# The first two column tiles of each mix stage interleaved chunk by chunk, and two mLSTM sums placed one output tile later

**Profiler page.** One profiled execution on the slowest core, in us unless ns is written; L12 is line 12 of the kernel. 1 busy time (PEld: TensorE's weight loads), 2 busy tenths in 40 slices (PEclk: granted clock), 3 DMA queues, 4 the chain that ended last, 5 costly groups with the idle time before them and its releaser, 6 DMA issues.

```text
span 2329.5 us, 34313 instructions
## 1 busy us (share of the span) xinstructions
PE 2219.6 (95%) x13230; PEld 1696.6 (73%) x13230; DVE 1318.3 (57%) x2361; ACT 1001.6 (43%) x1770; POOL 156.2 (7%) x112
## 2 busy tenths in 40 slices
PE   6999999998998999899999899999999998999999
PEld 4877784543786444378887699888788886798887
DVE  4724774111676311277738567777777646667776
ACT  3532341110554111264444655644554436556453
POOL 1000150000000000000044000000000152000000
PEclk9999999999999999999999999999999999999999
DMA  9966469999816999956635244566466444154662
GB/s 357 331 227 252 163 261 420 421 422 415 298 73 276 397 422 421 388 157 190 210 117 179 73 145 164 176 190 190 148 203 191 159 141 151 66 189 136 196 190 92
DMA packets 323394, 535.70 MB, mean 230 GB/s; under 512 B 16254, under 2 KB 204352, under 8 KB 298688
## 3 DMA queue, kind: packets, MB, share of 16 engines
q1 hardware_dynamic: 322316, 532.61, 63.9%
q10 hardware_dynamic: 948, 1.28, 0.2%
HBM read 532.81 MB, written 1.05 MB: 229 GB/s over the span
## 4 chain that ended last, share of the span: by engine, by line
PE 79%; DVE 7%; DMA 6%; ACT 3%; SPq 2%; issue 1%; POOL 1%; POOLq 0%; DVEq 0%; ACTq 0%
PE bank L704 15%; PE bank L1020 13%; PE bank L1196 10%; PE yacc L1058 10%; PE bank L1025 7%; DMA wring<-in_moe_w_up 4%; PE bank L688 2%; PE bank L1361 2%; PE yacc L721 2%; PE yacc L912 2%; PE bank L1441 1%; PE bank L775 1%; PE bank L869 1%; PE bank L739 1%; PE bank L1138 1%
## 5 line engine op out<-in xcount | busy, mean ns | idle before, releaser
L1609 ACT ACTIVATE arena<-bank 128x256 f32<-128x256 f32 (+4 forms) x374 | 143.9, 408 | 530.0 <-PE bank L704 116.0
L1020 PE MATMUL bank<-h_split,w_hi 128*128 128x512 f32 x1408 | 352.4, 392 | 0.0
L2666 DVE TENSOR_TENSOR w_lo<-wring,w_hi 128x1024 fp32r<-128x1024 f32 x264 | 307.5, 1218 | 3.4 <-ACT w_hi L1910 3.4
L1910 ACT ACTIVATE w_hi<-wring 128x1024 fp32r<-128x1024 f32 x264 | 277.5, 1055 | 53.4 <-PE yacc L1058 49.7
L1020 PEld LDWEIGHTS bank<-h_split,w_hi 128*128 128x128 f32 x1408 | 258.6, 189 | 51.4
L3318 POOL TENSOR_TENSOR wx_lo<-wring,wx_hi 128x1024 fp32r<-128x1024 f32 x42 | 107.9, 2571 | 1526.5 <-ACT wx_hi L1648 1526.5
L1025 PEld LDWEIGHTS bank<-h_split,w_lo 128*128 128x128 f32 x1408 | 192.8, 189 | 19.8 <-issue 4.0
L1025 PE MATMUL bank<-h_split,w_lo 128*128 128x256 f32 x1408 | 200.3, 284 | 3.6 <-ACT h_split L1822 3.6
L1196 PE MATMUL bank<-wring,arena 128*64 128x512 f32 x768 | 170.8, 599 | 10.3 <-DMA wring<-in_moe_w_up 8.1
L1196 PE MATMUL bank<-arena 128*64 128x512 f32 x672 | 168.8, 594 | 6.7 <-DMA expert_half<-in_moe_w_gate 2.5
L1922 ACT ACTIVATE H<-bank 128x256 f32<-128x256 f32 x176 | 67.2, 382 | 250.0 <-PE bank L1025 250.0
(11 more groups left out here) (449 smaller groups left out, 3986.7 us busy)
## 6 DMA issues: line engine op xcount, KB each, us to landing
wring<-in_ffn_w_in SPq DMA_DIRECT2D x176, 512.0 KB
wring<-in_w_ada SPq DMA_DIRECT2D x24, 2048.0 KB
wring<-in_ffn_w_out SPq DMA_DIRECT2D x88, 512.0 KB
wring<-in_w_in SPq DMA_DIRECT2D x20, 2048.0 KB
wring<-in_moe_w_down SPq DMA_DIRECT2D x32, 1024.0 KB, 23.9
wring<-in_moe_w_gate SPq DMA_DIRECT2D x32, 1024.0 KB, 19.2
wring<-in_moe_w_up SPq DMA_DIRECT2D x32, 1024.0 KB, 22.1
arena<-in_moe_w_gate SPq DMA_DIRECT2D x28, 1024.0 KB, 14.9
```

What stands on the lines that cost most here:

```text
L1020: return mm(b[:, :], r(w_hi[:, j % 2, g, c * HB:(c + 1) * HB]), r(h_split[:, c, :, :].rearrange("p a t -> p (a t)")), start=start, stop=st ...
L1609: ins = f(dst, bank_of(name)[0:dst.shape[0], 0:T] if src is None else src, func, **kw)
L1910: f(w_hi[:, j % 2, part, :].bitcast(F32R), wring[:, u % WSLOTS, part * DC * HB:(part + 1) * DC * HB], ACT.Copy).then_inc(w_hi_ready[part], 1)
L2666: tt(w_lo[:, j % 2, part, :].bitcast(F32R), wring[:, (u0 + j) % WSLOTS, part * DC * HB:(part + 1) * DC * HB], w_hi[:, j % 2, part, :], ALU ...
```

**Timings so far.**

- time, median of 3: 2338.24 us
- time of the profiled execution: 2331.28 us
- its span: 2329.5 us
- TensorE (PE) busy: 2219.6 us, 95%
- VectorE (DVE) busy: 1318.3 us, 57%
- ScalarE (ACT) busy: 1001.6 us, 43%
- GpSimd (POOL) busy: 156.2 us, 7%
- TensorE's share of the chain that ended last: 79%
- L704 (tile products of the split weights) in that chain: 15% of the span
- mean granted TensorE clock: 0.985

**Reference program.**

```python
def mlstm_layer(h, w_in, ..., gn_g, skip, w_out):
    ...
    hh = mlstm_chunkwise(q, k, v, log_i, log_f)          # 4 heads of 512 features, 256 tokens
    mu = hh.mean(-1, keepdims=True)
    var = jnp.square(hh - mu).mean(-1, keepdims=True)
    hh = (hh - mu) * lax.rsqrt(var + LN_EPS)
    hh = hh.transpose(0, 2, 1, 3).reshape(B, S, MLSTM_INNER).astype(h.dtype) * gn_g
    hh = (hh + skip * xc) * jax.nn.silu(z)
    return hh @ w_out

def second_block(x, ...):
    for l in range(DEPTH):                               # 2 layers
        x = x + FFN_RESID * swiglu_ffn(rms_norm(x, ffn1_norm[l]), ffn1_w_in[l], ffn1_w_out[l])
        h = rms_norm(x, mix_norm[l])
        uv, c_q, c_kv, k_rope, z, xbc, dt_raw, gates = jnp.split(h @ w_in[l], IN_OFFSETS, axis=-1)
        ...
```

**Change tried.** In each mix stage a new function makes the first two tiles together. For each chunk of x it issues, for both tiles, the product with the high and with the low weight; the products with the low part of x follow, tile by tile. Tiles from the third on are made as before. The sums of the last mLSTM head are issued one output tile later each. The other engines' programs are unchanged.

```diff
+            def first_products(phase, hi, lo):
+
+                first, tiles = split[phase]
+                n = tiles[0][2]
+                banks = [fill(tiles[q][0]) for q in range(2)]
+                for k in range(n):
+                    pe.wait_ge(x_hi_ready.sem, x_hi_ready.upto("pe"))
+                    for q, b in enumerate(banks):
+                        for w in range(2):
+                            if k == 0:
+                                pe.wait_ge((wt_hi_ready, wt_lo_ready)[w], first + q + 1)
+                            mm(b[:, 0:T], part_tile(w, phase, q)[:, k, :].bitcast(F32R), hi[:, k, :].bitcast(F32R),
+                               start=(k + w == 0), stop=False)
+                for q, b in enumerate(banks):
+                    for k in range(n):
+                        if q == 0:
+                            pe.wait_ge(x_lo_ready.sem, x_lo_ready.upto("pe"))
+                        last = mm(b[:, 0:T], part_tile(0, phase, q)[:, k, :].bitcast(F32R), lo[:, k, :].bitcast(F32R),
+                                  start=False, stop=(k == n - 1))
+                    filled(tiles[q][0], last)
+
...
             head_out(0, 0, 2)
             mlstm_num(NH - 1)
             head_out(0, 2)
-            head_out(1, 0, 1)
+            head_out(1, 0, 2)
             mlstm_mean(NH - 1)
-            head_out(1, 1, 3)
+            head_out(1, 2)
             mlstm_var(NH - 1)
-            head_out(1, 3)
             head_out(2)
             head_out(3)
...
                 weights(f"{t}cq", wait=False)
-                for m in range(QR // P):
-                    part_product(f"mix{l}", m, x_hi, x_lo, m == 0)
+                first_products(f"mix{l}", x_hi, x_lo)
+                for m in range(2, QR // P):
+                    part_product(f"mix{l}", m, x_hi, x_lo)
                 split_by(f"mix{l}", 2)
```

**Predicted.** The prediction took TensorE to lead the chain of waits in both the mix stages and the mLSTM stretch. Its sum was 2 x 6.5 - 0.7 = +12.3 us, giving 2350 us, range 2340 to 2357.

**Effect.** Slower: a run takes 0.58% more time than it did.

The changed kernel took 2349.61 us (median of 5 runs, 2346.83 to 2350.48) where the kernel before took 2338.01 us (median of 5, 2331.01 to 2338.74): a ratio of 1.0058, 95% interval 1.0042 to 1.0073. It is slower by about 11.6 us.

The account below looks back on a forecast made before the run.

Parts of the forecast that it names:

- The main cause: Mix stages: TensorE stops after three products until both parts of the second tile's weights are ready, 45 products from 1197.5 us.
- the first two tiles end about 5 us later: Mix stage: the first two tiles, which ended near 1199.9 us, end near 1203 at full clock, near 1205 with slower clock.
- the copy and the low part of the third tile: Mix stage: the third tile's weights wait for the first tile's buffer, so copy and split come exposed, 1.1 + 2.4 us.
- the term of 6.5 us: Each of the two mix stages: 6.5 us lost through the late first two tiles and the third tile's exposed weights.
- the mLSTM gain: Last mLSTM head: shorter VectorE subtraction shrinks the 2.30 us variance wait, half returning at its features; about 0.7 us gained.
- 3 to 7 us at the lower level after the stop: Mix stage: after TensorE's longer stop, the granted clock stays at the 1.2 GHz level for 3 to 7 us.

**Why the prediction was right.**

The change makes the first two column tiles of each layer's mix stage chunk by chunk together on TensorE, and issues two sums of the last mLSTM head later. The forecast was 2350 us, 12.3 us more than before, from 6.5 us lost in each mix stage and 0.7 us gained in the mLSTM layer. The kernel took 2349.61 us, 11.6 us more.

**The main cause, as forecast: TensorE waits inside its first chunk for the second tile's weights.** ScalarE copies them only behind the eight copies of x, and GpSimd subtracts their low part after that. The old order worked through 24 products of the first tile meanwhile. The new order needs both parts for its third and fourth product, and TensorE ran its products in the order in which they were issued, none of a later chunk ahead of these two. The trace shows the waits: 2.15 us for the copy and 2.90 us for the low part, in both mix stages nearly alike (2.24 and 2.90 in the second). Moving that one copy on ScalarE ahead of the normalisation, with TensorE's new order kept, brought the time to 2338.64 us, against 2338.05 us of the kernel before (ratio 1.0000, 0.9987 to 1.0013). The same moved line in the kernel before left it at 2338.97 us. So neither the order of the products nor the late copy makes the loss by itself; the order meets a copy that comes too late for it.

**The sum by parts.** The forecast had the first two tiles end about 5 us later, had the copy and the low part of the third tile (1.1 + 2.4 us) come exposed behind them, and put 6.5 us on each stage without saying how the two make 6.5. Counted from the first copy of x, the two tiles ended 4.3 us later in the first layer's stage (14.4 us after it, 1206.67 - 1192.29, against 10.1 us in the trace of the kernel before, 1199.95 - 1189.86) and 4.7 us later in the second's. Of the 3.5 us for the third tile TensorE waited 1.57 us in the first stage (0.39 + 1.18) and 1.53 us in the second (0.36 + 1.17); late products of the second tile and first products of the third covered the rest. The first stage had a term besides that the forecast did not name, a second fall of the clock: 16 products behind the third tile's wait ran at a granted clock of 0.54 and took 3.4 us (1209.42 to 1212.82), where the same 16 took 2.0 us before (1200.76 to 1202.74). From the first copy of x to the 32 narrow products behind the fifth tile it was 7.7 us more in the first layer's stage (26.41 against 18.67 us) and 6.7 us more in the second's (25.41 against 18.72), so the term of 6.5 us was 1.2 and 0.2 us too small.

The mechanism held, but that forecast and median lie within 0.7 us of each other is luck in part. The stages lost 14.4 us in the trace, and the mLSTM gain does not show in the time. The interval of the ratio, worked out in us, is 9.8 to 17.1 us and holds the forecast, the median and the 14.4 us alike; five runs of the kernel before spread over 7.7 us.

**The clock.** The old order had a granted clock of 0.52 over its first 7.1 us of work and made 28 products in them. Stopped, TensorE came out of 6.4 us with three products done and ran 13 more at 0.50, the 1.2 GHz level, before 0.99 was granted. The forecast of 3 to 7 us at the lower level after the stop was met about at its lower end, with 2.8 us in the first stage and 3.9 us in the second; with the new order of the mix stages but the mLSTM sums put back it was 6.0 and 5.3 us. The Trainium skill, TensorE: Matmul & The Clock Gate, section What's actually happening, says that the clock is throttled by default and that activity of the engine releases it. The trace agrees: with the second tile's weights copied early, TensorE had 0.99 granted 2.8 us after its first product in the first layer's stage, where the changed kernel, stopped twice, took 9.2 us. The old order, whose first eight products were spaced by the copies of x and took 3.2 us, lay between with 6.5 us (0.50 over 1190.4 to 1196.9 us).

**mLSTM, direction right, size not shown.** The forecast was that VectorE's subtraction ahead of the variance sum, moved into a gap of GpSimd's, gets shorter, that the wait of 2.30 us shrinks, and that half of it comes back at the last head: 0.7 us gained. It got shorter, 1.21 us instead of 3.42, and the wait went wholly. The Trainium skill, SBUF — State Buffer, section Who interferes with whom, says that a VectorE instruction on two tensors with both inputs in SBUF contends with GpSimd's reads. The trace agrees, the one subtraction having run beside GpSimd's and the other between two of them. But more came back than half: with the sums moved and the mix stages left as before, 1.13 us at the last head's features, as forecast in kind, and 0.68 us at the last tile of output weights, which the forecast had not seen. ScalarE copies the last three tiles of these weights behind the last head's features, and GpSimd's three subtractions follow them; a later last head pushes both. About 0.5 us of waiting were saved. In two of three traces with the sums in their old place the granted clock also fell behind the wait of 2.2 to 2.3 us, and the stretch from the second head's first output product to the layer norm's first sum took 43.3 and 43.5 us there, against 41.9 us where the clock stayed up and 41.8 to 41.9 us in the three traces with the moved sums. So the move also took away the occasion of a slower clock, which the forecast had not named. The time with the sums alone moved was 2338.06 us (ratio 0.9991, 0.9975 to 1.0006): no difference that can be told.

**What to carry to other kernels.**

Interleaving two tiles on an engine that ran its work in the order issued moved the second tile's operand waits to the front of the first tile. Before doing it, look up when every operand of the second tile is ready, on every engine that prepares it: here 6.3 us after the first product had started (1196.47 + 3.40 - 1193.54), and one copy issued earlier on another engine was the whole difference between 11.6 us lost and no loss that can be told.

Two tiles that run together also give back their buffers late and close together. With two buffers the third tile's preparation then has little left to hide behind, and what the interleaving gains (1.5 us here, with the weights in time) goes there.

**What the runs showed of the hardware that was not expected.**

- The same 712 tile products of a layer's mix stage took 81.00 us in some executions and 84.14 us in others, with a granted clock of 1.00 in both cases. With only the mLSTM sums moved, one stage took 80.99 us and the other 84.14; with the second tile's weights copied early, both took 84.14 us, in either order of the products. It is a pace that changes between executions and stretches and that the granted clock does not show; two profiled executions can differ by 3 us a stage for this alone. What sets it was not tried.
- The clock fell while TensorE was busy. In the first stage of the changed kernel 0.54 was granted over 1209.4 to 1212.7 us, when TensorE had been waiting for 0.39 and 1.18 us shortly before; in the second stage it was 1.00 behind the same waits and fell to 0.54 over 1892.7 to 1896.0 us, within a stretch without a wait. It does not need the stops of the changed kernel: with only the mLSTM sums moved, whose mix stages are the old ones, the second stage had the lower level over 25 products, after 22 us in which TensorE was busy for all but 0.1 us:

```profile
1878.70:1883.90 5.20, 5.20 (x25) 5.20 (x26) 0.00 (x0) 0.20 (x1) 0.00 (x0) 0.50 0.61 203
```

- Such a fall did not come every time. With the second tile's weights copied early the clock stayed at 1.00 over 1198.1 to 1208.4 us of the first stage, and behind the same wait of 2.2 to 2.3 us ahead of the variance product it fell in two traces (0.58 and 0.66 over the next 4.1 and 5.0 us) and stayed at 1.00 in a third. What sets it was not tried.
- GpSimd's subtraction of a weight tile took 3.40 us where it began beside the last of VectorE's eight subtractions on x, and 2.40 us alone.
